# Decoder block: the last head's norm and turn move behind the first chunk's weight mixes and products at the opening of the branch projection

## The diff under test

On VectorE, the last head's norm moves from before the token sums of unit 0 to after t2, t4, the token sums and t1 of unit 0's first chunk. The token sums of the differential branch, for unit 1, move from before to after the three mixes of unit 0's second chunk. On TensorE, the turn of the last head moves from behind p7 of the second chunk to behind p5 of the first chunk: p2, p4, p6 and p5 now come before it. As the token sums are now made after t2 and t4, p6 also waits for them; p6 stands ahead of p5.

```diff
--- before.py
+++ after.py
@@ -886,12 +886,12 @@
                         pe.wait_ge(part_read, part_no["b", HEADS - 1])
                     if c == 0 and p == "p2" and u == LAST - 1:
                         pe.wait_ge(mixT_made, 2 * OUT_BLOCKS)
-                    if c == 0 and p == "p5":
+                    if c == 0 and p in ("p5", "p6"):
                         pe.wait_ge(sums_made, (2, 3, 3, 3, 5, 5)[u])
                     product(u, p, c)
                     if (u, p, c) == (0, "p1", 0):
                         attend("b", HEADS - 1)
-                    if (u, p, c) == (0, "p7", 1):
+                    if (u, p, c) == (0, "p5", 0):
                         attend("h", HEADS - 1)
                     if (u, p, c) in turn_at:
                         group = turn_at.index((u, p, c))
@@ -1654,22 +1654,27 @@
             mix(0, "t3", 1)
             for u in range(4):
                 for c in range(2):
-                    if u == 0:
-                        h11, h12, h21, h22 = halves((sbT, diffT)[c])
-                        if c == 0:
-                            dve.wait_ge(part_made, part_no["o", HEADS - 1])
-                        else:
-                            dve.wait_ge(part_read, part_no["h", HEADS - 1])
+                    if (u, c) == (0, 0):
+                        h11, h12, h21, h22 = halves(sbT)
+                        dve.wait_ge(part_made, part_no["o", HEADS - 1])
                         dve.tensor_tensor(sum_of[c][2], h11, h21, ALU.subtract)
-                        if c == 0:
-                            dve.drain().then_inc(sums_made, 1)
-                            gate_ends(PAIRS - 1)
-                            dve.drain().then_inc(gates_made, 1)
-                            norm_head(HEADS - 1)
-                            dve.wait_ge(part_read, part_no["b", HEADS - 1])
+                        dve.drain().then_inc(sums_made, 1)
+                        gate_ends(PAIRS - 1)
+                        dve.drain().then_inc(gates_made, 1)
+                        mix(u, "t2", c)
+                        mix(u, "t4", c)
+                        dve.wait_ge(part_read, part_no["b", HEADS - 1])
                         sum_tokens(h11, h12, h21, h22, sum_of[c][0], sum_of[c][1], sum_of[c][3])
+                        mix(u, "t1", c)
+                        norm_head(HEADS - 1)
+                        continue
                     for t in ("t2", "t4", "t1"):
                         mix(u, t, c)
+                    if u == 0:
+                        h11, h12, h21, h22 = halves(diffT)
+                        dve.wait_ge(part_read, part_no["h", HEADS - 1])
+                        dve.tensor_tensor(sum_of[c][2], h11, h21, ALU.subtract)
+                        sum_tokens(h11, h12, h21, h22, sum_of[c][0], sum_of[c][1], sum_of[c][3])
                     if u and c == 0:
                         open_gate(u - 1)
                 for c in range(2):
```

## What the kernel has to compute

```python
o_diff = rms_norm(o_diff, g_subln[l]) * (1.0 - lambda_init)      # per head, 8 heads of 128
y_diff = o_diff.reshape(b, s, DIFF_WIDTH) @ w_br_diff[l]          # 1024 -> 2048
...
y_sb = o_sb.reshape(b, s, SB_WIDTH) @ w_br_sb[l]                  # 1024 -> 2048
gates = jax.nn.sigmoid(h @ w_gate[l]).reshape(b, s, N_BRANCHES, d)
mixed = gates[:, :, 0] * y_diff + gates[:, :, 1] * y_sb
x = x + mixed @ w_out[l]
...                                                               # experts: 32, top 2 of one group
return rms_norm(x, g_final)
```

## The kernel as it stood

| | before |
|---|---|
| time, median of 3 runs | 1700.55 us (1698.5 to 1700.84) |
| profiled execution: time, span | 1701.0 us, 1699.3 us |
| PE busy, share of the span | 1295.0 us, 76% |
| DVE busy | 583.6 us, 34% |
| ACT busy | 221.8 us, 13% |
| chain that ended last | PE 55%, DMA 38%, DVE 2% |
| L861, matmuls from `ring` and `qkv` (128 x 512) | x224, 102.7 us busy, idle before them 3.2 us, 2.8 of it for VectorE L1606 |

### One profiled run, no edit

How to read it: one execution, slowest core, us unless ns; L and a number is a source line. 1 busy time by engine, 2 the same in 40 slices (tenths; PEclk the granted TensorE clock), 3 DMA queues, 4 the chain that set the end, 5 groups by cost and what they waited for, 6 DMA issues and landing times.

```text
span 1699.3 us, 15824 instructions
## 1 busy us (share of the span) xinstructions
PE 1295.0 (76%) x5806; PEld 559.1 (33%) x5806; DVE 583.6 (34%) x930; ACT 221.8 (13%) x466; POOL 59.7 (4%) x108
## 2 busy tenths in 40 slices
PE   8999999999999999987474584564665644854745
PEld 4444444445444444443131131131221311311311
DVE  6655445676686776741020020010200200200203
ACT  2000000334243200120010010010100100100101
POOL 0012000001010000110000000000000000000000
PEclk9999999999999999998787797797787877977977
DMA  8555442533345547469999999999999999999996
GB/s 305 195 159 194 164 182 74 217 115 141 147 149 156 179 160 247 149 261 381 429 426 428 427 430 427 429 427 429 428 428 430 426 430 427 429 428 427 429 426 256
DMA packets 63709, 526.48 MB, mean 310 GB/s; under 512 B 5536, under 2 KB 5872, under 8 KB 37680
## 3 DMA queue, kind: packets, MB, share of 16 engines
q1 hardware_dynamic: 62656, 524.31, 76.2%
q0 software_dynamic: 416, 1.38, 0.3%
q10 hardware_dynamic: 592, 0.21, 0.1%
HBM read 523.77 MB, written 2.10 MB: 309 GB/s over the span
## 4 chain that ended last, share of the span: by engine, by line
PE 55%; DMA 38%; DVE 2%; SPq 2%; issue 1%; DVEq 1%; ACT 0%; ACTq 0%
DMA ring<-in_w_up_gate 25%; PE bank L720 14%; DMA ring<-in_w_down 13%; PE bank L818 11%; PE bank L861 11%; PE bank L1022 8%; PE bank L1040 4%; PE bank L694 2%; SPq L456 1%; PE bank L1001 1%; PE bank L761 1%; PE bank L980 1%; DMA x_tok<-in_x 0%; PE bank L655 0%; PE bank L971 0%
## 5 line engine op out<-in xcount | busy, mean ns | idle before, releaser
L1022 PE MATMUL bank<-ring,hT 128*32 128x512 f32 x960 | 132.9, 716 | 107.9 <-DMA ring<-in_w_up_gate 107.9
L1022 PE MATMUL bank<-qkv,hT 128*32 128x512 f32 x480 | 123.1, 671 | 88.1 <-DMA gates<-in_w_up 82.6
L1846 DVE TENSOR_TENSOR small_mem<-small_mem,bank 128x512 f32<-128x512 f32 x8 | 5.5, 688 | 406.2 <-ACT small_mem L1245 406.2
L1040 PE MATMUL bank<-qkv,small_mem 128*32 128x512 f32 x256 | 73.9, 742 | 66.8 <-DMA gates<-in_w_down 66.8
L1022 PE MATMUL bank<-gates,hT 128*32 128x512 f32 x480 | 123.0, 672 | 0.0
L1040 PE MATMUL bank<-ring,small_mem 128*32 128x512 f32 x448 | 64.9, 744 | 71.7 <-DMA ring<-in_w_down 71.7
L818 PE MATMUL bank<-ring,hT 128*128 128x512 f32 x256 | 118.6, 596 | 0.0
L861 PE MATMUL bank<-ring,qkv 128*128 128x512 f32 x224 | 102.7, 600 | 3.2 <-DVE ring L1606 2.8
L1850 DVE COPY hT<-bank 128x512 f32<-128x512 f32 x14 | 9.0, 686 | 266.1 <-PE bank L1040 266.1
L1022 PEld LDWEIGHTS bank<-ring,hT 128*32 128x32 f32 x960 | 34.0, 129 | 201.8 <-issue 112.5
L1022 PEld LDWEIGHTS bank<-qkv,hT 128*32 128x32 f32 x480 | 34.1, 122 | 164.4 <-issue 163.7
(11 more groups left out here) (302 smaller groups left out, 1582.9 us busy)
## 6 DMA issues: line engine op xcount, KB each, us to landing
ring<-in_w_up_gate SPq DMA_DIRECT2D x62, 2048.0 KB, 21.7
qkv<-in_w_up SPq DMA_DIRECT2D x32, 2048.0 KB, 15.2
gates<-in_w_up SPq DMA_DIRECT2D x30, 2048.0 KB, 23.9
ring<-in_w_down SPq DMA_DIRECT2D x30, 2048.0 KB, 20.3
ring<-in_w_in SPq DMA_DIRECT2D x48, 1024.0 KB, 7.1
ring<-in_w_gate SPq DMA_DIRECT2D x32, 1024.0 KB, 7.2
qkv<-in_w_down SPq DMA_DIRECT2D x16, 2048.0 KB, 17.3
gates<-in_w_down SPq DMA_DIRECT2D x16, 2048.0 KB, 25.9
```

The costliest lines, as they stand in the source:

```text
L1022: mm = pe.matmul(bank[w][c, :], xgT[:, k, c], weights[j][:, kk], start=(k == 0), stop=(k == KD - 1), tile_position=(0, j * SLOTS))
L1040: mm = pe.matmul(bank[4 + b][c, :], actT[:, f, c], weights[j][:, f % 2 * OUT_BLOCKS + b], start=(f == 0), stop=(f == FF // P - 1), tile_po ...
```

## Measured

Run time stayed within half a per cent, down by 0.31%.

| | before | after |
|---|---|---|
| time, median | 1700.84 us (1698.5 to 1701.84) | 1695.67 us (1694.89 to 1696.59) |
| profiled execution's span | 1699.3 us | 1693.5 us |
| ratio after / before | | 0.9969, 95% interval 0.9961 to 0.9977 |

The kernel became 5.2 us faster, 0.31%. The figures of before come from more runs than those shown ahead of the prediction, with the same spread.

The account below looks back on a forecast made before the run. TensorE was taken to set the end where the change acts; 2.78 us of idling, 1.62 of slow matmuls and some 0.2 of turn wait sum to 4.6 us, all passing to the end: 1695.9 us, range 1693.7 to 1699.0.

Parts of the forecast that it names:

- sum of 4.6 us: Unit 0 on TensorE: 2.78 us of idling, 1.62 us of slow matmuls and some 0.2 us of turn wait go.
- The slow matmuls behind the stop: First p4 of unit 0: its four matmul instructions take 3.39 us instead of 1.77, so 1.62 us go.
- the loss at the stops: TensorE in unit 0: 2.78 us idle before the first p4 and some 0.2 us of turn wait go.
- The passage to the end: Behind unit 0: all 4.6 us reach the end; expert weight transfers start when TensorE frees their slots, near 790 us.
- ScalarE's later sigmoids: Two sigmoids, 7.13 us, end near 566.6 instead of 560.0; bank copy about 567.3, wanted by TensorE at 568.0.
- The strongest way to a slower time: Bank copy and additions come 2 us late, TensorE stops twice with slow matmuls: 1703 us; chance of slower 0.04.
- The norm, forecast to be ready with nothing to spare: Last head's norm on VectorE runs until 557.2 us, just when TensorE asks for the normed head.

## Afterwards

### Why the prediction came true, and the term in it that was too small

The prediction was 1695.9 us, from a sum of 4.6 us; 1695.67 us was measured, 0.31% faster. That the two times lie within 0.3 us of each other is partly luck: the time fell by 5.2 us, 0.6 more than the sum, but the sum had been taken from 1700.55 us, the median of three runs, which lies 0.3 us under the 1700.84 us of nine.

In what follows, unit 0 is the first of the branch projection's four units: products p1 to p7, each over two chunks, with four matmul instructions for a chunk. VectorE makes weight sums for some products (t4 for p4, t2 for p6, t1 for p5) and token sums for others; the turn is TensorE's transposes of the last head's normed output.

- **The main cause.** Before, TensorE stopped ahead of unit 0's first p4, because VectorE made the weight sum t4 only after the last head's norm (3.5 us) and the token sums (2.3 us). The change puts the norm behind the mixes and the turn, which needs the norm, behind four more products. From p1 of its second chunk to the start of its last product, unit 0 became 4.93 us shorter (20.82 us in place of 25.75), and the time fell by 5.2 us (ratio 0.9969, 0.9961 to 0.9977). With the norm moved as in the change, but the first token sums left ahead of t2 and t4, the kernel took 1695.42 us: the place of these sums doesn't matter once the norm is out of the way. It does matter while the norm stays first: with the norm and the turn in their old places and only t2 and t4 made ahead of the token sums, the kernel took 1697.57 us.
- **Three parts of the change have to go together**: the norm behind the mixes, the later turn, and the second chunk's token sums behind its mixes. This was reckoned from start times on VectorE and then shown. With the turn moved and VectorE's order left as it was, the kernel took 1705.35 us; with VectorE's new order and the turn in its old place, 1704.63 us; with the whole change except that the second chunk's token sums stay ahead of its mixes, 1699.10 us. The first keeps the stop (3.46 us) and adds one of 2.65 us at the second chunk's p4, the second stops at the turn (6.52 us), the third at the second chunk's p4 (2.65 us).
- **The slow matmuls behind the stop.** The prediction took 1.62 us for them, on the ground that the granted clock between 555 and 560 us was 0.66, a mean of 2.4 and 1.2 GHz. The mechanism stands: when the stop was filled with six more matmuls of the same shape, the granted clock of that window was 1.00, and unit 0 took 1.45 us less than before though p4 began as late as before. The Trainium skill, TensorE: Matmul & The Clock Gate, section "What's actually happening", describes a gate with just these two levels that is set by how busy TensorE has been; the trace agrees, with matmuls that start 0.43 us apart before the stop and 0.85 us after it.
- **The term that was mis-sized** is the loss at the stops, taken as 2.78 + 0.2 us; it measures 3.39 us. The sum used idle times, which the profile counts from the end of a group, and a group's last matmul is drawn longer than it holds TensorE up: four matmuls show 1.94 us, while in full flow the next four start 1.72 us after them. By starts, the turn came 0.39 us late instead of 0.2 (three products of 1.72 us from 545.19 end at 550.34, turn at 550.73), p4 3.00 us late instead of 2.78 (550.97 + 1.72 = 552.69, against 555.69), and p4's slow matmuls cost 3.23 - 1.72 = 1.51 us instead of 1.62: 4.90 us in all, against 4.93 measured. The Trainium skill, Perfetto Trace Analysis, section "Tensor Engine Instruction (MATMUL, LD_WEIGHTS)", says that the end of a TensorE instruction is computed from its size and not observed; the 0.22 us between 1.94 and 1.72 fits that.
- **The passage to the end** was forecast as complete: no idle place on TensorE that takes the gain up, and the experts' weight transfers that much sooner. That was right. No new wait arose on TensorE up to 757 us, and the transfer that opens the experts' part came 5.75 us sooner in the profiled pair. What goes beyond unit 0 was in no term of the sum. It is mostly one group of sixteen router matmuls, which took 2.97 us at a granted clock of 0.63 in the profiled execution of before and 1.98 us at 1.00 in that of after; in those of six other kernels it took 1.98 or 2.51 us, with no relation to the length of unit 0. How much of it is in the medians isn't known.
- **ScalarE's later sigmoids** were forecast to end near 566.6 us, and the copy that frees the next unit's bank near 567.3. They ended at 566.61, the copy at 567.31, and TensorE needs that bank at 567.9 (566.17 + 1.72):

```profile
566.71 0.60 ACT L1185 ACTIVATE small_mem<-bank 128x512 f32<-128x512 f32 x1
```

The strongest way to a slower time had been that this copy and the additions behind it come 2 us late and stop TensorE there; with 0.6 us to spare that didn't happen, and no run here shows what a late copy would cost. The norm, forecast to be ready with nothing to spare, was about 0.2 us early: its last instruction ended at 557.01 and the turn began at 557.37, while before, where the turn did wait for the norm, it began 0.18 us after that instruction's end (550.55, 550.73).

### What to carry to other kernels

Where a fast engine works in order for a slower consumer, write down when each of its results is asked for and sort its work by that; a result that only a movable consumer wants goes last, and that consumer moves with it. Move every part that shares the wait: half of such a change can be worse than none (1705.35 us with the turn alone moved and 1704.63 us with VectorE's order alone, against 1700.84). Look for the smaller change too: two weight sums made ahead of the token sums, with nothing else moved, gave 1697.57 us. Price a TensorE stop by the distance between starts, and add the matmuls at half clock behind it when it was a long one.

### What the runs showed of the hardware

In unit 0, what a stop cost TensorE beyond its own length went with how long it was. By starts, the matmuls behind it took 0.1 us or less more than at full clock after the stops of 0.66 and 0.40 us, 1.5 to 1.8 us more after idle times of 2.65, 2.78 and 3.46 us, and 2.6 us more after one of 6.52 us (eight matmuls in 5.99 us instead of 3.43). The granted clock of the 3.5 us behind the stop of 3.46 us was 0.51, and the matmuls behind each of these longer stops started at about half the rate: the clock had fallen to its lower level, 1.2 GHz, after every stop of 2.65 us or more seen in unit 0.

The length of a stop alone doesn't settle it. Ahead of the router's sixteen matmuls TensorE was idle for 0.78 and then 0.6 us in all eight kernels, with eight transposes between, and the granted clock over those sixteen was 0.63 in the profile of before, 0.75 with only t2 and t4 moved ahead of the token sums, and 1.00 in the six others.

Products that fill a long stop and compute nothing of use made unit 0 shorter by 1.45 us; the kernel with them took 1699.17 us against 1700.98 us, a difference whose interval just reaches zero.
